# The middle tap of a convolution on ScalarE, and dt multiplied into the decay blocks of a state-space layer

## What was changed

ScalarE computes the middle tap and the bias of each unit in one instruction, straight after the two copies into `conv_in`; its waits for the free buffer go with it. VectorE adds the other four taps (k = 0, 1, 3, 4). `x_diag` and GpSimd's two products for it are gone: VectorE multiplies each of the eight 128x128 decay blocks by dt of its position s and by the masked C.B in one instruction, and adds the two directions; TensorE then has four diagonal products a group, with x itself, where it had eight. `segments` gives its eight products of 128 columns as two of 512.

```diff
--- before.py
+++ after.py
@@ -408,7 +408,7 @@
         b_tok = [sb(f"b_tok{s}", [P, TT, P]) for s in range(2)]
         x_tok = sb("x_tok", [P, TT, GW])
         xs = [sb(f"x_weighted{s}", [P, 2, GW]) for s in range(4)]
-        x_diag = sb("x_diag", [P, 2, GW])
+        after_chunk = sb("la_after_chunk", [P, TT, 2 * HEADS])
         decay = sb("decay", [P, 2, HPG, P])
         steps_to = sb("la_by_column", [P, 2, HPG, P])
         cb_masked = sb("cb_masked", [P, 2, P])
@@ -445,9 +445,10 @@
 
         def quarter(q):
             return gates[q // 2][:, q % 2 * HALF:(q % 2 + 1) * HALF]
-        after = x_diag[:].rearrange("p a b -> p (a b)").rearrange("p (t h) -> p t h", t=TT)
+        after = after_chunk[:]
 
         rows_in, group_in, gate_in = sem("ssd_rows_in"), [sem(f"group_rows_in{s}") for s in range(2)], sem("gate_bias_in")
+        centre_done = sem("conv_centre_done")
         pad_in, pad_done, conv_done, feat_done = sem("pad_in"), sem("pad_done"), sem("conv_done"), sem("feat_done")
         turned_mm, tok_done, left_done = sem("unit_turned"), sem("tok_done"), sem("left_done")
         c_conv, cT_done, bT_done, z_done = sem("c_conv"), sem("cT_done"), sem("bT_done"), sem("z_done")
@@ -456,7 +457,7 @@
         w_mm, w_exp, w_done = sem("state_weights_mm"), sem("state_weights_exp"), sem("state_weights_done")
         step_made, seg_mm, seg_exp = sem("la_by_column_done"), sem("seg_mm"), sem("seg_exp")
         cb_mm, cb_done, m_done = sem("cb_mm"), sem("cb_masked_done"), sem("decay_weighted")
-        xs_done, xs_used, xd_done, skip_done = sem("x_weighted_done"), sem("x_weighted_used"), sem("x_diag_done"), sem("y_skip_done")
+        xs_done, xs_used, skip_done, m_part = sem("x_weighted_done"), sem("x_weighted_used"), sem("y_skip_done"), sem("decay_part_weighted")
         states_added, state_copied, off_mm, diag_mm = sem("states_added"), sem("state_copied"), sem("off_mm"), sem("diag_mm")
         y_diag, off_done, y_done, y_sq, y_scale, y_out = sem("y_diag_added"), sem("y_off_scaled"), sem("y_gated"), sem("y_squared"), sem("y_scaled"), keep["y_out"]
         sin_in, sin_done, lat_sq, lat_mean, lat_rooted = sem("sin_in"), sem("sin_done"), sem("lat_squared"), sem("lat_mean"), sem("lat_rooted")
@@ -580,14 +581,6 @@
                 g = at(s, 5)
                 if g is not None:
                     pool.wait_ge(tok_done, 3 * g + 3)
-                    if g:
-                        pool.wait_ge(diag_mm, g)
-                    else:
-                        pool.wait_ge(w_mm, 1)
-                    for d in range(2):
-                        last = nc.gpsimd.tensor_tensor(heads(x_diag[:, d, :]), heads(x_tok[:, 0, :]),
-                                                       per_head(dt_tab[:, 0, group_heads(g, d)]), ALU.mult)
-                    last.then_inc(xd_done, 1)
                     pool.wait_ge(w_done, 1)
                     for p in range(1, 5 if in_psum(g) else TT):
                         weigh(g, p)
@@ -624,7 +617,7 @@
                 else:
                     if g and i == 1:
                         act.wait_ge(xs_done, g * (TT - 1))
-                        act.wait_ge(xd_done, g)
+                        act.wait_ge(diag_mm, g)
                         act.wait_ge(skip_done, g)
                     to = x_tok[:, :, (i - 1) * P:i * P]
                 nc.scalar.activation(to, turned[:].rearrange("p (t c) -> p t c", t=TT), ACT.Copy).then_inc(tok_done, 1)
@@ -639,6 +632,14 @@
                         nc.scalar.activation(pad[:, h * TT // 2:(h + 1) * TT // 2, EDGE:EDGE + P],
                                              proj[(2 * u + h) % 3][:].rearrange("p (t c) -> p t c", t=TT // 2),
                                              ACT.Copy).then_inc(pad_in, 1)
+                    act.wait_ge(pad_in, 2 * u + 2)
+                    if u >= 2:
+                        act.wait_ge(turned_mm, u - 1)
+                        if u % 3 == 2:
+                            act.wait_ge(bT_done, u // 3 + 1)
+                    ch = unit_channels(u) * (TAPS + 1)
+                    nc.scalar.activation(acc[u % 2][:], pad[:, :, EDGE:EDGE + P], ACT.Identity, scale=vec[:, ch + EDGE:ch + EDGE + 1],
+                                         bias=vec[:, ch + TAPS:ch + TAPS + 1]).then_inc(centre_done, 1)
                 if unit(s - 3) and s > 3:
                     token_layout(s - 3)
                 g = at(s, 1)
@@ -751,6 +752,20 @@
                         conv_steps += 1
                 last.then_inc(done, 1)
 
+            def conv_around(to, source, channels, done):
+                nonlocal conv_steps
+                ch = channels * (TAPS + 1)
+                for n, k in enumerate((0, 1, 3, 4)):
+                    if n:
+                        dve.wait_ge(conv_step, conv_steps)
+                    last = nc.vector.scalar_tensor_tensor(out=to, in0=source(k), scalar=vec[:, ch + k:ch + k + 1], in1=to,
+                                                          op0=ALU.mult, op1=ALU.add)
+                    if n < 3:
+                        last.then_inc(conv_step, 1)
+                        conv_steps += 1
+                last.then_inc(done, 1)
+
             def dt_chain(part):
 
                 v, e, z, z2 = by_dt
@@ -884,12 +899,9 @@
                     for n in slot_tiles(s + 1):
                         w.split_lo(dve, n)
                 if unit(u):
+                    dve.wait_ge(centre_done, u + 1)
                     dve.wait_ge(pad_done, u + 1)
-                    if u >= 2:
-                        dve.wait_ge(turned_mm, u - 1)
-                        if u % 3 == 2:
-                            dve.wait_ge(bT_done, u // 3 + 1)
-                    conv(acc[u % 2][:], lambda k: pad[:, :, k:k + P], unit_channels(u), conv_done)
+                    conv_around(acc[u % 2][:], lambda k: pad[:, :, k:k + P], unit_channels(u), conv_done)
                 if s == 5:
                     dve.wait_ge(w_exp, 2)
                     for d in range(2):
@@ -925,8 +937,15 @@
                                             ALU.mult).then_inc(cb_done, 1)
                     dve.wait_ge(cb_done, g + 1)
                     dve.wait_ge(seg_exp, g + 1)
-                    nc.vector.tensor_tensor(decay[:], decay[:], cb_masked[:].unsqueeze(2).to_broadcast([P, 2, HPG, P]),
-                                            ALU.mult).then_inc(m_done, 1)
+                    for d in range(2):
+                        for h in range(HPG):
+                            q = d * HEADS + g * HPG + h
+                            last = nc.vector.scalar_tensor_tensor(out=decay[:, d, h, :], in0=decay[:, d, h, :],
+                                                                  scalar=dt_tab[:, 0, q:q + 1], in1=cb_masked[:, d, :],
+                                                                  op0=ALU.mult, op1=ALU.mult)
+                    last.then_inc(m_part, 1)
+                    dve.wait_ge(m_part, g + 1)
+                    nc.vector.tensor_tensor(decay[:, 0], decay[:, 0], decay[:, 1], ALU.add).then_inc(m_done, 1)
                 if s < UNITS:
                     gated_sum(s)
                 g = at(s, 6)
@@ -1045,9 +1064,8 @@
                 pe.wait_ge(step_made, g + 1)
                 pe.wait_ge(tok_done, 3 * g + 1)
                 for d in range(2):
-                    for h in range(HPG):
-                        q = (d * HPG + h) * P
-                        last = pe.matmul(turned[:, q:q + P], tri[:, 2 + d, :], steps_to[:, d, h, :], start=True, stop=True)
+                    last = pe.matmul(turned[:, d * HALF:(d + 1) * HALF], tri[:, 2 + d, :],
+                                     steps_to[:, d].rearrange("p h c -> p (h c)"), start=True, stop=True)
                 last.then_inc(seg_mm, 1)
 
             def states_mm(g, lo, hi):
@@ -1110,13 +1128,12 @@
                 g = at(s, 5)
                 if g is not None:
                     pe.wait_ge(m_done, g + 1)
-                    pe.wait_ge(xd_done, g + 1)
+                    pe.wait_ge(tok_done, 3 * g + 3)
                     if g == 0:
                         pe.wait_ge(w_exp, 2)
                     for h in range(HPG):
                         hs = slice(h * HD, (h + 1) * HD)
-                        for d in range(2):
-                            last = pe.matmul(right[:, hs], decay[:, d, h, :], x_diag[:, d, hs], start=d == 0, stop=d == 1)
+                        last = pe.matmul(right[:, hs], decay[:, 0, h, :], x_tok[:, 0, hs], start=True, stop=True)
                     last.then_inc(diag_mm, 1)
                 g = at(s, 8)
                 if g is not None:
```

## The program it belongs to

```python
xbc = silu(centred_depthwise_conv(xbc, conv_w, conv_b))    # 5 taps along the sequence, and a bias
xh, Bm, Cm = split(xbc)                                    # 32 heads of 64, 8 groups of 4 heads, state 128
dt_f, dt_b = softplus(dt_raw + bias)                       # one dt a head and direction
# for each direction, inside a chunk (l, s are positions in it):
xs = x * dt
decay_ls = exp(where(s <= l, la_cum[l] - la_cum[s], -inf))
cb = C[l] . B[s]
y_diag[l] = sum_s cb * decay_ls * xs[s]
chunk_states = sum_s B[s] * (xs[s] * decay_end[s])
y = y_f + y_b + d_skip * xh
```

## Where the time went without the edit

| what | value |
|---|---|
| time, median of 3 runs | 798.99 us (797.44 to 800.54) |
| the profiled execution's own time | 796.67 us |
| its span, on the slowest core | 794.8 us |
| spans of the 8 cores | 786.5 to 794.8 us |
| granted TensorE clock, mean of the core | 0.987 |
| PE busy | 741.8 us (93%) |
| DVE busy | 611.5 us (77%) |
| ACT busy | 423.0 us (53%) |
| POOL busy | 196.7 us (25%) |
| first tap on DVE (L742), 128x1024 | 24 x 915 ns |
| other four taps on DVE (L747), 128x1024 | 96 x 1348 ns |

### Profiler output for the unedited kernel

One profiled execution on the slowest core, in us unless ns is written; L12 is line 12 of the kernel. 1 busy time (PEld: TensorE's weight loads), 2 busy tenths in 40 slices (PEclk: granted clock), 3 DMA queues, 4 the chain that ended last, 5 costly groups with the idle time before them and its releaser, 6 DMA issues. The chain is left out here.

```text
span 794.8 us, 10286 instructions; the slowest of 8 cores (786.5 to 794.8 us)
## 1 busy us (share of the span) xinstructions
PE 741.8 (93%) x3824; PEld 617.3 (78%) x3824; DVE 611.5 (77%) x781; ACT 423.0 (53%) x616; POOL 196.7 (25%) x272
## 2 busy tenths in 40 slices
PE   2999999999999999999999998999799998699997
PEld 2997778888888888888888865787577776478885
DVE  3743998788698786987768777587788776889886
ACT  5554245734534335343353464676476664678874
POOL 1001021607134171351713584200121121000000
PEclk9999999999999999999999999899999999999999
DMA  8705113121221212223122156629223317759990
GB/s 246 234 15 175 70 53 106 54 89 62 71 66 53 100 61 74 72 106 120 54 69 64 54 179 201 210 79 309 89 80 133 131 56 252 250 186 336 340 327 29
DMA packets 29586, 104.42 MB, mean 131 GB/s; under 512 B 3936, under 2 KB 4320, under 8 KB 29408
## 3 DMA queue, kind: packets, MB, share of 16 engines
q1 hardware_dynamic: 28512, 100.61, 38.3%
q0 software_dynamic: 1024, 3.15, 1.3%
HBM read 102.17 MB, written 1.57 MB: 131 GB/s over the span
## 5 line engine op out<-in xcount | busy, mean ns | idle before, releaser
L197 DVE TENSOR_TENSOR w_lo<-w_raw,w_hi 128x1024 fp32r<-128x1024 f32 x116 | 151.0, 1334 | 58.2 <-ACT w_hi L193 57.5
L207 PE MATMUL proj<-hT_hi,w_hi 128*128 128x512 f32 x384 | 154.9, 403 | 2.8 <-DVE w_lo L197 1.7
L208 PE MATMUL proj<-hT_lo,w_hi 128*128 128x512 f32 x384 | 151.7, 395 | 0.0
L209 PE MATMUL proj<-hT_hi,w_lo 128*128 128x512 f32 x384 | 150.9, 393 | 0.0
L193 ACT ACTIVATE w_hi<-w_raw 128x1024 fp32r<-128x1024 f32 x116 | 118.6, 1056 | 52.9 <-PE proj L209 32.8
L747 DVE SCALAR_TENSOR_TENSOR conv_sum<-conv_in,vec,conv_sum 128x1024 f32<-128x1024 f32 x96 | 129.4, 1348 | 3.4
L207 PEld LDWEIGHTS proj<-hT_hi,w_hi 128*128 128x128 f32 x384 | 72.2, 188 | 19.6 <-DVE w_lo L197 2.0
L209 PEld LDWEIGHTS proj<-hT_hi,w_lo 128*128 128x128 f32 x384 | 72.2, 188 | 16.6
L208 PEld LDWEIGHTS proj<-hT_lo,w_hi 128*128 128x128 f32 x384 | 72.3, 188 | 15.4
L532 POOL TENSOR_TENSOR conv_in<-conv_in,vec 128x14 f32<-128x14 f32 x48 | 12.3, 256 | 239.5 <-ACT conv_in L639 239.5
L690 ACT ACTIVATE conv_sum<-conv_sum 128x1024 f32<-128x1024 f32 x24 | 25.5, 1062 | 82.0 <-DVE conv_sum L747 82.0
(11 more groups left out here) (378 smaller groups left out, 1768.6 us busy)
## 6 DMA issues: line engine op xcount, KB each, us to landing
w_raw<-in_stream SPq DMA_DIRECT2D x124, 512.0 KB, 4.8
w_raw_ahead<-in_stream SPq DMA_DIRECT2D x49, 512.0 KB, 8.1
n_x<-in_x SPq DMA_DIRECT2D x8, 512.0 KB, 9.6
group_rows<-in_rows POOLq DMA_DIRECT2D x8, 256.0 KB, 4.1
scratch_y<-y_off POOLq DMA_DIRECT2D x8, 128.0 KB, 2.7
probs<-scratch_y SPq DMA_DIRECT2D x1, 1024.0 KB, 7.7
tail_post_row<-in_rows SPq DMA_DIRECT2D x2, 512.0 KB, 11.8
n_row<-in_rows SPq DMA_DIRECT2D x1, 512.0 KB, 6.6
```

Source lines behind the costliest of these rows:

```text
L197: self.nc.vector.tensor_tensor(self.lo_of(n)[:], self.raw_of(n)[:], self.hi_of(n)[:].bitcast(F32), ALU.subtract).then_inc(self.lo_done, 1)
L207: pe.matmul(out, a[0], b[0], start=start, stop=False)
L208: pe.matmul(out, a[0], b[1], start=False, stop=False)
L209: return pe.matmul(out, a[1], b[0], start=False, stop=stop)
```

## Forecast, written ahead of the run

TensorE was taken as the limit of the group loop, busy 49.92 of 50 us. The terms -7 + 6.5 + 4.5 + 1 - 1 = +4 led from 798.99 to about 803 us; 802 was taken, range 794 to 808.

## Measured

New time over old: 1.0181, so slower.

The changed kernel takes 813.95 us (median of 4 runs, 812.09 to 814.15) against 799.12 us for the kernel before (median of 4, 797.44 to 800.54). The ratio is 1.0181, with a 95% interval of 1.0156 to 1.0206: 14.8 us slower.

The account below looks back on a forecast made before the run.

Parts of the forecast that it names:

- as likely unchanged as slower: Whole kernel: within 0.5% had chance 0.40, slower by over 0.5% had 0.38.
- +4 was forecast: Group loop: -7 us from diagonal products, +6.5 from the b_tok wait, +4.5 from delayed state additions.
- TensorE saves 0.87 us a group on the diagonal products: Group loop: eight fewer pass records on TensorE save about 0.87 us a group, 7 us in all.
- The saving is lost because the tap stands ahead of b_tok: Group loop: ScalarE's tap, about 1.05 us, delays b_tok; segments start about where they did, +6.5 us.
- Two wide segment products save next to nothing: Group loop: four segment records of 512 columns take about as long as sixteen of 128.
- The longer decay block holds up the state additions, +4.5 us: Group slots: VectorE's decay work grows 1.9 us; three groups lose about 1.3 us each, three 0 to 0.4.
- The last group costs about 1 us: Last group: its decay, in short gate slots where VectorE is nearly full, costs about 1 us.
- The start gives back 1 us: Start, where TensorE waits a little: lighter VectorE convolutions give back about 1 us.
- The forecast of the other side: With b_tok slack and small VectorE products about 0.2 us, 7 us stay: 792 us; faster by over 0.5%, chance 0.22.

Follow-up runs that it names:

- the tile's old name: Changed kernel's decay part alone, convolution wholly on VectorE as before, sums of log decay in a tile of old name and shape x_diag: 811.35 us, ratio 1.0158.

## Looking back

### Why the prediction was wrong

The main cause of the measured 14.8 us is the cutting of one decay product of 128x1024 on VectorE into eight small ones. Cut into eight in the kernel before, with nothing else changed, that product made the kernel 9.7 us slower (808.4 against 798.7 us). In its trace 5.0 us of that lie in the scan up to attention, most of it in the last group, where GpSimd works beside the small products, and 5.3 us lie ahead of the scan, where loads land later; why they do is not known. The whole decay part of the change, with the convolution as before, makes 12.6 us (ratio 1.0158). ScalarE's tap alone costs about 0.5 us from the first unit's transposes to attention; in the whole change it costs more, because there TensorE waits for what stands behind it.

The prediction was 802 us with a range of 794 to 808, as likely unchanged as slower. The direction it leaned to was right, the size was not. On the mean of the cores the change costs 5.4 us from the first to the 22nd unit's transposes, where +4 was forecast; 3.8 us from there to attention, where +1 was forecast; 5.1 us at the start, where -1 was forecast; and 1.2 us behind the start of attention, for which nothing was forecast and no experiment gives a reason.

- **TensorE saves 0.87 us a group on the diagonal products: right.** The trace of the changed kernel shows 0.90 us (1.74 against 0.84 us from these products to the next). From the first to the 22nd unit's transposes, on the slowest cores, TensorE's busy time fell from 341.2 to 337.1 us.
- **The saving is lost because the tap stands ahead of b_tok (B by token, which the segment products need) on ScalarE: right.** TensorE waits for b_tok eight times, mostly 0.83 us, 8.0 us in all (the first of them stands where it waited 1.2 us for GpSimd before). With the tap behind the copy of b_tok the stretch from the first to the 22nd unit was 5.9 us shorter. The tap itself was put at 1.05 us and measures 1.25.
- **Two wide segment products save next to nothing: right.** In the kernel before they gave a ratio of 0.9997 (0.9982 to 1.0012).
- **The longer decay block holds up the state additions, +4.5 us: right in kind and nearly in size.** From the first decay instruction to the state additions it takes 2.84 us where it took 1.14, the forecast was 1.9 us more and it is 1.7. The waits grew from 0.8 to 4.2 us in the listing of the slowest cores. Little of this is the cutting: eight plain products instead of one, in the kernel before, made it 1.63 us, and the rest is the multiplication by dt in them (about 0.5 us) and the addition (about 0.7 us).
- **The last group costs about 1 us: wrong, this term was mis-sized.** The diagonal products wait 3.0 us, and the part from the 22nd unit to attention grew by 3.8 us. The small products had been priced by VectorE working alone. In the last group GpSimd runs its products at the same time, and the eight take 4.69 us instead of 2.19; with GpSimd held back they took 2.20 us and the matmuls waited 0.1 us. Before the change the one large product took 1.27 us in that place, beside GpSimd, hardly more than its 1.23 elsewhere. The two engines take turns instruction by instruction: each pair, one of GpSimd's and one of VectorE's, starts 0.62 us after the one before. The Trainium skill, "SBUF — State Buffer", section "SBUF: two separate sides", says that VectorE with two SBUF inputs and a GpSimd instruction that reads SBUF share a port pair, which one of them holds for a whole instruction while the other is blocked. By that rule one large instruction waits at most once and eight small ones may wait eight times; the traces agree in this. They do not show the two wholly one after the other: alone GpSimd's product takes 0.61 us and VectorE's 0.27 (2.19 / 8), 0.88 together, and a pair takes 0.62.
- **In the same place the sum had no term for TensorE's clock.** Seven of the eight cores get a stretch of 3.4 or 6.8 us at half clock (1.2 instead of 2.4 GHz) near the end of the wait. Core 1 waits the same 3.0 us and has no such stretch: there the part from the 22nd unit to attention took 53.0 us, 0.6 over the mean of the kernel before, against 55.9 to 57.2 us on the other seven. So most of the 3.8 us comes with the half clock, and the wait by itself costs little of it. Eight small products in the kernel before fit this: 57.5 to 58.0 us on the four cores with 6.8 us at half clock there, 53.0 to 54.9 on the others.
- **The start gives back 1 us, since VectorE's convolutions are lighter: wrong, and the largest miss.** The start costs 5.1 us (1.2 up to the first projection, 3.9 from there to the first transposes). The small loads land later: the load of the positions lands 6.8 us after its issue on the mean of the cores before, and 10.0 us in the changed kernel, and VectorE can't begin its work of the scan without it. This comes with the eight decay products alone, in a kernel where nothing else was changed (45.6 against 41.9 us from the first projection to the first transposes), and in all eight traced kernels that have them. It doesn't come with the tap alone or with the wide segment products, and it doesn't go away with the tile's old name. It is not only the small loads: in the first 10 us of the kernel all DMA together moved 211 GB/s on the mean of the cores before, 156 in the changed kernel and 157 in the one with eight products alone. The first decay product runs more than 130 us after the start, so it is not the work of these products that delays the loads but something about the program that has them, in which only VectorE's instructions differ. What that is stays open.
- **The forecast of the other side, the b_tok wait having slack and small products at 0.2 us: neither held.** The wait had no slack, and the products take 2.19 / 8 = 0.27 us each at best. Without the multiplication by dt they do take 1.71 / 8 = 0.21 us.

With the tap behind the copy of b_tok and GpSimd held back beside the last decay block, the changed kernel took 804.16 us, 9.8 us less. What stays above the kernel before is then 5.5 us. In the trace of that kernel the start is late by 5.7 us, the scan up to attention is 1.8 us longer and the rest 1.2 us. Only 1.5 us of the gain lie in the last group: GpSimd's products come later there, and TensorE waits 1.8 us for them.

### What to carry to other kernels

An operation that is cut into pieces on VectorE is priced by its pieces in every place where it runs: here 1.23 us became 2.19 us plus an addition of 0.69 when VectorE was alone, and 4.69 us plus 1.09 us beside GpSimd. Work taken from TensorE counts only if what it waits for next is ready that much earlier; ask who stands behind it, and what the change has put in front of that one. A wait may cost more than its length: in the last group 3.0 us cost 0.6 on the core that kept its clock and 3.4 to 4.7 on the others. A saving in total busy time (all engines but ScalarE fell here) says nothing until the waits are placed.

### What the runs showed of the hardware

Eight plain VectorE products of 128x128 from SBUF take 1.71 us in a row, 0.21 us each, where a single product of the same 1024 columns takes 1.23 us. The Trainium skill, "VectorE: DVE Perf Modes", section "The TRN2 errata — SBUF-src ops pay a fixed extra latency per instruction", says that instructions with SBUF sources pay a fixed extra time each, so that many small ones pay it many times; the trace agrees that there is a fixed time, with (1.71 - 1.23) / 7 = 0.07 us for each further instruction. Eight that also multiply by a scalar of each partition take 2.19 us, 0.06 us more each.

VectorE instructions of 128x128 slow down to 0.59 us each on the mean of eight while GpSimd runs 128x256 products on SBUF, and one of 128x1024 goes from 1.23 to 1.27 us beside such work. It is GpSimd that loses then: the product that ran beside the large one took 1.59 us, against 0.61 alone and 0.66 beside the small ones.

Around the 3.0 us wait TensorE's granted clock averages 0.89 over 16 us, where it was 1.00 in the same place before. On the one core of the changed kernel that shows no half-clock stretch there, the way from the last diagonal products to attention took 27.1 us, against 30.3 us on the mean of all cores.

The program with 56 more VectorE instructions and no other difference lands the same load of the positions 3.0 us later (9.8 against 6.8 us after its issue), long before any of these instructions runs. Even the row of the first normalisation, whose load is issued 1.2 us after the start, took 7.6 us in that kernel and 8.0 in the changed one instead of 6.3, on the mean of the cores. The runs do not tell why.
